# Adding each gathered V row set one unit later on TensorE in a retention/attention/PEER layer

### What is the reference?

```python
h = x + mixer_output(ret_o, gate, mla_lat, ret_gn_w, w_uv, w_o)
...
u = jnp.take(u_tab, expert, axis=0)
a = jax.nn.gelu(jnp.einsum('td,thkd->thk', xb, u), approximate=False) * g
v = jnp.take(v_tab, expert, axis=0)
return jnp.einsum('thk,thkd->td', a, v)
...
h = h + peer_ffn(rms_norm(h, ln2_w), peer_w_q, peer_sub_keys, peer_u, peer_v)
```

### What was edited?

`V_AFTER` is the unit in which PE adds the first two V sets. It was 16 + 8 = 24 and is 25: each V set is added one unit later in PE's order of work, and the ends of the tiles (`finish_at`) and the number of units move with it. The order of the gathers and of DVE's dots stays.

```diff
 DOTS = 2
 UNITS = PICKS // DOTS
 GROUP_UNITS = GROUP // DOTS
-V_AFTER = GROUP_UNITS + LAG // DOTS
+V_AFTER = GROUP_UNITS + LAG // DOTS + 1
 ALL_UNITS = UNITS * TILES + V_AFTER
```

### Where does the old version spend its time?

One profiled execution on the slowest core, in us unless ns is written; L12 is line 12 of the kernel. 1 busy time (PEld: TensorE's weight loads), 2 busy tenths in 40 slices (PEclk: granted clock), 3 DMA queues, 4 the chain that ended last, 5 costly groups with the idle time before them and its releaser, 6 DMA issues.

```text
span 2032.9 us, 18855 instructions
## 1 busy us (share of the span) xinstructions
PE 1584.4 (78%) x6519; PEld 641.6 (32%) x6519; DVE 1251.8 (62%) x3207; ACT 252.8 (12%) x568; POOL 1229.4 (60%) x1307
## 2 busy tenths in 40 slices
PE   8987688885798878797898866878887666566677
PEld 4573334460244442233342530213535100000000
DVE  2459785569865576657565489885446964544430
ACT  2311012110122011011230000112110000000000
POOL 1114466656777656567657557676565677677774
PEclk9789879896799988897899886868789766666679
DMA  7749979999999999999999999999999999999998
GB/s 294 267 159 411 380 308 410 409 409 372 387 410 411 409 407 408 408 410 411 410 367 409 395 409 408 394 384 399 356 410 409 409 391 409 410 410 409 409 410 335
DMA packets 223742, 783.78 MB, mean 386 GB/s; under 512 B 26816, under 2 KB 33856, under 8 KB 222496
## 3 DMA queue, kind: packets, MB, share of 16 engines
q0 software_dynamic: 187280, 689.13, 85.8%
q1 hardware_dynamic: 34640, 90.81, 11.7%
q10 hardware_dynamic: 1728, 2.65, 0.3%
HBM read 775.31 MB, written 7.19 MB: 385 GB/s over the span
## 4 chain that ended last, share of the span: by engine, by line
PE 31%; DMA 29%; DVE 20%; POOL 13%; issue 6%; ACT 2%; SPq 0%; DVEq 0%; POOLq 0%; ACTq 0%
DMA rows<-in_v,pair_idx 23%; PE acc L1012 9%; DVE rows L1681 8%; POOL rows L648 6%; POOL rows L658 6%; PE F L700 4%; DMA rows<-in_u,eidx 3%; PE F L907 3%; PE F L941 3%; PE F L872 2%; PE F L827 1%; PE acc L683 1%; DVE work L1557 1%; DVE work L1565 1%; DVE work L1559 1%
## 5 line engine op out<-in xcount | busy, mean ns | idle before, releaser
L1012 PE MATMUL acc<-rows,spread_w 128*32 128x512 f32 x2560 | 796.4, 752 | 321.2 <-DMA rows<-in_v,pair_idx 320.5
L1681 DVE CUSTOM_DVE_ANT_0 rows<-rows,xps 128x1024 f32<-128x1024 f32 x640 | 764.8, 1218 | 453.7 <-DMA rows<-in_u,eidx 451.2
L648 POOL DMA_INDIRECT rows<-in_u,eidx x640 | 608.4, 951 | 390.2 <-PE acc L1012 164.8
L658 POOL DMA_INDIRECT rows<-in_v,pair_idx x640 | 606.9, 948 | 306.8 <-issue 154.3
L1012 PEld LDWEIGHTS acc<-rows,spread_w 128*32 128x32 f32 x2560 | 113.5, 120 | 886.0 <-DMA rows<-in_v,pair_idx 734.2
L941 PE MATMUL F<-work,wblk 128*128 128x128 f32 x1072 | 143.0, 294 | 14.4 <-DMA wblk<-in_w_q 10.8
L941 PEld LDWEIGHTS F<-work,wblk 128*128 128x128 f32 x1072 | 134.4, 206 | 43.1 <-issue 27.3
L700 PE MATMUL F<-wblk,work 128*128 128x512 f32 (+1 forms) x192 | 82.3, 579 | 6.0 <-ACT work L1110 4.6
L907 PE MATMUL F<-w_o_kept,work 128*128 128x512 f32 x120 | 57.6, 628 | 2.9 <-ACT work L1209 2.9
L1681 DVE DVE_READ_ACCUMULATOR2_ANT dots<- 128x1 f32 x640 | 52.5, 82 | 0.0
L700 PE MATMUL F<-wblk,hbuf 128*128 128x512 f32 (+1 forms) x96 | 47.1, 574 | 6.2 <-ACT work L1122 5.4
(11 more groups left out here) (276 smaller groups left out, 1474.6 us busy)
## 6 DMA issues: line engine op xcount, KB each, us to landing
wblk<-in_w_q SPq DMA_DIRECT2D x67, 512.0 KB, 7.5
wblk<-in_w_in SPq DMA_DIRECT2D x40, 512.0 KB, 7.0
rows<-in_u,eidx POOLq DMA_INDIRECT x640, 10.8
rows<-in_v,pair_idx POOLq DMA_INDIRECT x640, 11.5
rows<-in_w_in POOLq DMA_DIRECT2D x4, 2048.0 KB, 11.9
rows<-in_w_q POOLq DMA_DIRECT2D x13, 512.0 KB, 9.6
wblk<-in_w_o SPq DMA_DIRECT2D x10, 512.0 KB, 10.1
w_o_kept<-in_w_o SPq DMA_DIRECT2D x6, 512.0 KB, 9.7
```

Of the source, the lines that this page charges most:

```text
L648: nc.gpsimd.indirect_dma_start(row_slot[u_place(n) % SLOTS], None, a["u"], bass.IndirectOffsetOnAxis(eidx[:, t % 2, pick:pick + 1], 0)).th ...
L658: nc.gpsimd.indirect_dma_start(row_slot[v_place(n) % SLOTS], None, a["v"], bass.IndirectOffsetOnAxis(pair_idx[:, t % 2, item:item + 1], 0) ...
L1012: last = mm(acc[lo:lo + ROPE, 512 * c:512 * c + 512], spread_w[:, g % 2, at:at + ROPE], row_slot[v_place(q) % SLOTS][:, 512 * c:512 * c + ...
L1681: v.tensor_tensor_reduce(row_slot[at % SLOTS], row_slot[at % SLOTS], xps[:, :], 1.0, 0.0, ALU.mult, ALU.add, dots[:, g % 2, k:k + 1]).then ...
```

### How long did it take before?

| | |
|---|---|
| median of 3 runs | 2032.17 us (2030.33 to 2038.9) |
| profiled execution, its own time | 2034.73 us |
| its span | 2032.9 us |
| PE busy | 1584.4 us (78%) |
| DVE busy | 1251.8 us (62%) |
| POOL busy | 1229.4 us (60%) |
| indirect gathers, share of the DMA engines | 85.8% |
| add of a V set, one 512-column matmul (L1012) | 752 ns mean, 2560 of them |
| dots of a U set (L1681) | 1218 ns mean, 640 of them |

### Did it help?

Run time stayed within half a per cent, up by 0.44%.

The kernel with the V sets added one unit later took 2044.02 us (median of 22 runs, 2034.21 to 2052.26); beside it the kernel before took 2034.66 us (22 runs, 2027.98 to 2042.38). The ratio is 1.0044 with a 95% interval of 1.0031 to 1.0057: slower by 9 us, and clear of noise. The profiled execution of the kernel after took 2049.31 us, at the high end of its runs, with a span of 2047.5 us against 2032.9 before, so the two traces show a bigger difference (14.6 us) than the medians do. 2.0 us of it are there before the first changed add: the gather of U set 54 is issued at 242.1 us in the trace before and at 244.1 us in the one after.

What follows compares the result with a forecast made beforehand. Gathers were taken to bound the kernel from about 250 us on. Held V sets cost 9 us and earlier products gain 5 us, +4 us in all: 2036 us, 8 times in 10 between 2016 and 2058.

Steps and rivals of the forecast that it cites:

- The bound: From about 250 us to the end, gathers set the pace: one 512 KB row set lands every 1.28 us.
- The price: In the ring of 13 slots, V sets held over PE's waiting steps drain the queue sooner: 9 us likeliest.
- The sum: Over the whole kernel, 9 us lost less 5 us gained makes it 4 us slower.
- The gain: Where DVE waits for PE's products, as in the residual, PE coming one unit earlier saves 5 us.
- The other side: Stages' PE products gate the dips; early PE fills half the missing bandwidth: 2016 us; chance 0.25 of over 0.5% faster.

Runs made afterwards that it cites:

- the first four experiments: Against kernel before: V sets late in tile 2 alone, 1.0064; late from tile 3 on, 0.9993; first pair on time, rest late, 1.0015; first pair late alone, 1.0015.

### Why was the prediction right in its direction and short in its size?

The main cause: the kernel is slower because in the second tile, where the first V sets are added, V sets wait in their slots behind PE's steps; POOL, which issues all gathers in order, stands for those slots, and the DMA engines run short. From 330 to 380 us they moved 365 GB/s instead of 409 GB/s, and 234 GB/s in the worst 5 us. With the late adds in that tile alone the kernel was slower by a ratio of 1.0064 (1.0040 to 1.0088); with them in all the other tiles instead it was 0.9993 (0.9972 to 1.0015). With only three pairs of V sets put back in their old places (sets 0 and 1, 14 and 15, 22 and 23), and 317 left late, the ratio was 1.0003 (0.9982 to 1.0025).

- **The bound** was read rightly from about 305 us on. It was said that gathers of 1.28 us for each set of 512 KB pace the kernel from about 250 us on. From 380 to 1400 us both kernels move 401 GB/s. Before 305 us they did not set the pace: from 255 to 275 us the kernel before moved 157 GB/s, and there the first add was displaced. The Trainium skill ("DMA: Bandwidth & Descriptors", "Anatomy of one DMA — SWDGE (gpsimd) path") fits about 2.0 us plus the bytes at 436 GB/s to one DMA from this path, an estimate of 3.2 us for 512 KB alone. The shortest V gather landed in 4.1 us in the kernel before, which is near it; the median of 11.5 us before and 10.6 us after is far over it. That the rest is time in the queue is inferred and not shown.
- **The price**, two V sets held in the ring of 13 slots over steps in which PE waits for DVE or ScalarE, is the mechanism that was measured. POOL's wait for PE's adds grew from 164.8 to 232.8 us, and its wait for DVE's dots, said to shrink a little, fell from 147.4 to 95.1 us. In the four kernels in which V sets 22 and 23 were late, POOL stood 7.35 to 9.38 us for their slot, and at most 2.83 us in the four in which they were not. But a stand is not yet a loss. With that pair late alone POOL stood 9.38 us, and 19 sets later the gathers were 4.4 us behind, where two executions of one order part by 3.2 us. The DMA engines moved 398 GB/s from 330 to 380 us in that kernel; only with the pairs behind it late as well, when POOL stood again for 3.5 us four sets later, did they fall to 365 to 368 GB/s.
- **The sum** was 5 us too small: +4 us was forecast and +9 us measured (1.0044, 1.0031 to 1.0057). Its terms are wrong, so that it came as near as it did is partly luck. About 20 stage steps of all tiles were to lose up to 2.6 us each, and a third to a half of them was to be paid whole. That would be 17 to 26 us and not the 9 us that were entered. The runs put the loss in one tile, and there a single held pair stops POOL for 7 to 9 us: the held add waits for one full round through DVE and ScalarE, not for the 2.6 us in which two sets land. In tiles 3 to 5 POOL's wait for PE grew too, to 209.6 us over the span in the kernel that is late only there, with a stand of 8.65 us among them, and the time did not move, as the DMA engines kept moving over 400 GB/s behind it.
- **The gain** of 5 us, DVE waiting less for PE's products, did not reach the end. DVE's residual did wait 17.3 us instead of 25.2 us for the output projection. 13.5 us of the 25.2 were in the first tile, ahead of the first V set, and could not shrink (13.4 us after). The waits in the third and the fifth tile, 2.5 and 1.6 us, were gone, and that of the second was 3.9 instead of 7.5 us. The kernel late from the third tile on lost the waits of the third and the fifth tile as well, and its time was within its interval of no change.
- **A step that was missing**: the adds fill gaps of PE. In the first unit of the second tile the residual and two V sets, 5 us of PE, had stood in the gap in which DVE rotates q and k. One unit later they stand behind the transposes that end the gap. PE idled 4.48 us instead and did the transposes at 1.2 GHz, in 3.62 instead of 1.93 us, and the next gather came 4.5 us late. Late alone, this first pair made the ratio 1.0015 (0.9995 to 1.0035). The Trainium skill ("Trainium Architecture — The Big Picture", "Inside one NeuronCore") says that each engine runs its own stream and meets the others only at semaphores; the trace agrees, since PE stood at the semaphore of DVE's rotation for those 4.48 us, and did not pull the adds ahead of the transposes although their V gathers had been issued from 230.4 us on.
- **The other side**, 2016 us by PE's earlier arrival filling half of the missing bandwidth, did not happen: the slices that were short before are as short after (350 GB/s where 356 stood), and three more are short.

What is shown is the tile, by the times, and the two places in it at which POOL stands for late sets, by the traces. Not shown is the size of each pair's part in the time: the first pair and sets 22 and 23, timed alone, came out at 1.0015 and 1.0013 with intervals that hold 1. That three pairs decide the time rests on their ratio of 1.0003 against 1.0044 alone. In the one trace of that kernel the gathers are 6.3 us behind at U set 96, since POOL stands 2.93 and 3.61 us for the next late sets; it draws level only after 1400 us, and why stays open. Open as well is why the held sets drain the DMA engines in the second tile and not in the later ones.

### What carries over to other kernels?

When transfers are issued in order into a shared ring, a buffer released late stalls every transfer behind it; ask of each consumer what stands in front of its release, and count the full round trip of that wait, not the time that a set takes to land. Then look at the rate of the transfers behind the stall: one stand of 8.65 us left it over 400 GB/s here, and one of 7.71 us with another of 3.47 us just behind it went with a fall from 410 to 234 GB/s. And work that waits for nothing is worth most in the gap in which its engine waits for another: before moving it, look at what ended the idle time just before and behind it.

### What did the runs show of the hardware that was not expected?

What a short idleness of PE costs behind it can differ much between two executions. With V sets 22 and 23 late alone, PE idled 4.51 us for a landing and was then granted 0.50 of its clock (1.2 GHz) for the 13 us from 319 us on (28 matmuls in 12.13 us of busy time); in the kernel before, the same stretch had a mean of 0.92 after an idleness of 4.33 us (44 matmuls in 12.17 us). The late add therefore came later still. The kernel late only from tile 3 on, whose order is that of the kernel before up to there, was granted 0.56 from 320 to 330 us. Executions of the same program so part by some microseconds: the 30 runs of the kernel before that stood beside the first four experiments spread from 2026.18 to 2045.89 us, and the 2 to 4 us of a single pair could not be told from that in 12 runs.

A stand of the engine that issues the transfers did not lower the rate by itself. With 8.65 us of it at 1160 us the DMA engines kept moving 402 GB/s and more; with 7.71 us before U set 77 and 3.47 us before U set 81 they fell to 376, 234 and 293 GB/s in the three stretches of 5 us from 345 us on.
